# Two-layer decoder trunk with a mixture of experts: 22 places for expert weights, the residual in PSUM, and no products for the clock alone

## The chip, the cores and the metric

The kernel runs on one core of a Trainium2 chip. The metric is the device time of one launch in microseconds, as the median over runs; lower is better.

## What is computed

The input is 256 tokens of width 1024 in float32. Each of two layers adds three gated token mixers (a short convolution, latent attention with rotary keys, stick-breaking attention) to the residual, and after that a mixture of 32 experts, of which each token uses two out of one group of eight. The mixers share one input projection; the experts are full float32.

```python
def hybrid_layer(x, ...):
    h = rms_norm(x, attn_norm)
    proj = h @ w_in                                   # 1024 x 6560
    y_a = short_conv_mixer(...); y_b = mla_mixer(...); y_c = stick_breaking_mixer(...)
    merged = gates[:, :, 0] * y_a + gates[:, :, 1] * y_b + gates[:, :, 2] * y_c
    x = x + merged @ w_o
    h2 = rms_norm(x, ffn_norm)
    return x + hierarchical_moe(h2, ...)

def hierarchical_moe(h, w_rg, b_rg, w_re, b_re, w_g, w_u, w_d):
    g_w, g_idx = lax.top_k(softmax(h @ w_rg + b_rg), 1)          # 1 of 4 groups
    e_w, e_idx = lax.top_k(softmax(logits of that group), 2)     # 2 of its 8 experts
    e_w = e_w / sum(e_w)
    for e in range(32):
        out += combine[:, e] * ((silu(h @ w_g[e]) * (h @ w_u[e])) @ w_d[e])
```

The result is the RMS norm of x after both layers, times `final_norm`.

## The kernel before, in words

Everything is written engine by engine, each with its own list of instructions; semaphores tie them together. Lines are those of the kernel before.

**Weights.** SP (L528) walks one list of units in a fixed order (`unit_list`, L188) and issues one DMA for each, mostly 1 MB: the columns of `w_in`, the mixers' output weights, the four units of `w_o`, then for each of 8 quads of experts four gate units (`eg`), four up units (`eu`) and four down units (`ed`), 96 MB of experts a layer. A unit goes to the place that comes free first (`slots_of_units`, L237), and SP waits there (L590) for the product that last reads that place. There are 14 places in `ring`, and for expert units alone 6 spare ones that lie over mixer tiles which are dead by then (`spare_from`, L233, names the product from which each may be written).

**PSUM and order.** `make_plan` (L117) hands out the 8 PSUM banks in the order of PE's program, and counts which product may be waited for (`wait_pe`) and which read frees a bank (`wait_read`).

**Output projection and router.** PE multiplies `merged` with `w_o` into 4 banks of 512 columns (L949); VectorE adds each to the residual `xs` (`add_tile`, L1250). A tile's eight 128-column pieces are turned by PE (`turn_x`, L680) and copied to `hT` with the norm's gain by VectorE and ScalarE; the router's product reads `hT` (`route_tile`, L689). The row norm comes from ScalarE's squares (`squares`, L1058) and four small steps on VectorE (`row_scale`, L1266). `keep_awake` (L644) then puts 18 products of the identity on PE, while VectorE chooses group and experts with some 20 small steps up to `member` (L1560). PE ranks the tokens within each expert (L964 to L969), VectorE makes the selection matrices (`slots_of`, L1593), ScalarE has meanwhile written the scaled rows `xn` (L1193).

**Experts.** For each quad PE gathers 32 tokens for each of 4 experts (L982), turns the weighted selection (L989), makes gate and up products (L734, four column groups of the array at once), turns them (L743), makes the down products (L1012) and scatters them into four banks that accumulate over all quads (L1024). In the first quad VectorE also queues the blocks of experts with more than 32 tokens (`queue_blocks`, L1616); these are worked off after quad 3 (`further_blocks`, L746), with their weights loaded again (L568). In the last quad `keep_awake` puts 16 products of the identity (L1004) ahead of the wait for the down units. At the end the four banks are added to `xs`, and the next layer turns `xs` (or the final norm is taken).

**Mixers.** Of these the change touches the scores of stick-breaking attention (L830, contraction over 64 rows) and two products with values (L887, L926, 64 columns of output).

## Time and profile before

| | us |
|---|---|
| median of 3 runs (1047.78 to 1050.42) | 1049.3 |
| the profiled execution | 1045.74 |
| its span, from the first to the last instruction | 1044.0 |
| PE busy, of the span | 953.1 (91%) |
| VectorE busy | 365.4 (35%) |
| ScalarE busy | 181.4 (17%) |
| HBM read | 283.77 MB, 273 GB/s over the span |

PE's busy time is high everywhere because records of products that run side by side, or wait inside the array, count as busy. The DMA share by slices says more: it is low while the mixers run, and full while the experts run. A float32 product leaves two records on PE, a transpose one; `128*32` in a row is a product that uses 32 of the array's 128 columns.

### The profile page before, as it was taken

The page shows a single profiled execution, that of the slowest core. Times are in us where ns is not written, and L with a number is a line of the kernel's source. Part 1 is how long each engine was busy: PE and PEld are TensorE (multiplying, and loading weights), DVE is VectorE, ACT ScalarE, POOL GpSimd, SP SyncE. Part 2 cuts the span into 40 slices and gives each one's busy share as a digit, 9 for nine tenths or more (in the row PEclk, how much of TensorE's full clock was granted, in tenths as well). Part 3 has the DMA queues.
Part 4 walks back from the last instruction along what each step waited for, and adds up shares of the span by engine and source line. Part 5 has one row for each costly group of instructions (what it writes and reads, how often), then busy time and mean ns, then how long its engine had stood idle before and what let it go on. Part 6 is the DMA issues. An engine that isn't in the chain of part 4 may idle for free.

```text
span 1044.0 us, 14357 instructions
## 1 busy us (share of the span) xinstructions
PE 953.1 (91%) x6196; PEld 672.3 (64%) x6196; DVE 365.4 (35%) x671; ACT 181.4 (17%) x428; POOL 14.4 (1%) x44
## 2 busy tenths in 40 slices
PE   8999999999988988897899999999999988877765
PEld 5788787888564544553548887888884744444433
DVE  2123633873244130321130416548643342211103
ACT  3140103110031110111120401121101311110102
POOL 0000000000000000000000000000000000000000
PEclk9999999999998997998999999999999989998989
DMA  9974226442559999999999142444533699999993
GB/s 269 352 267 161 81 88 235 161 180 105 199 238 373 422 424 423 424 422 424 410 269 390 57 160 81 158 165 161 202 139 143 245 422 422 422 424 422 424 422 162
DMA packets 78496, 285.78 MB, mean 274 GB/s; under 512 B 20320, under 2 KB 22368, under 8 KB 53472
## 3 DMA queue, kind: packets, MB, share of 16 engines
q1 hardware_dynamic: 78432, 284.84, 69.5%
q8 instruction: 50, 0.82, 0.3%
q14 instruction: 14, 0.11, 0.0%
HBM read 283.77 MB, written 1.05 MB: 273 GB/s over the span
## 4 chain that ended last, share of the span: by engine, by line
PE 75%; DMA 16%; DVE 4%; issue 2%; ACT 1%; SPq 1%; DVEq 0%; ACTq 0%
PE bank L662 29%; PE bank L722 8%; DMA area<-in_w_exp_down 8%; PE bank L949 5%; DMA ring<-in_w_exp_down 5%; PE bank L734 5%; PE bank L676 5%; PE bank L1012 4%; PE bank L1024 4%; PE bank L982 3%; DMA hT<-in_w_exp_up 3%; DVE area L1642 2%; PE bank L901 1%; PE bank L868 1%; PE bank L694 1%
## 5 line engine op out<-in xcount | busy, mean ns | idle before, releaser
L662 PE MATMUL bank<-hT,ring 128*128 128x256 f32 x1408 | 308.9, 379 | 0.0
L662 PEld LDWEIGHTS bank<-hT,ring 128*128 128x128 f32 x1408 | 266.9, 190 | 37.9 <-issue 1.9
L734 PE MATMUL bank<-ring,area 128*32 128x256 f32 x1408 | 122.5, 389 | 9.1 <-DMA hT<-in_w_exp_up 4.6
L734 PE MATMUL bank<-area 128*32 128x256 f32 x544 | 100.1, 393 | 7.6 <-DMA ring<-in_w_exp_up 5.4
L734 PEld LDWEIGHTS bank<-ring,area 128*32 128x32 f32 x1408 | 61.1, 112 | 42.6 <-issue 14.1
L722 PE MATMUL bank<-area,ring 128*128 128x256 f32 x384 | 86.5, 379 | 0.0
L1012 PE MATMUL bank<-ring,area 128*32 128x512 f32 x368 | 65.2, 662 | 19.1 <-DMA area<-in_w_exp_down 8.8
L1024 PE MATMUL bank<-area 128*128 128x512 f32 x128 | 64.3, 649 | 19.9 <-issue 19.9
L1299 DVE RECIPROCAL area<-area 128x512 f32<-128x512 f32 x24 | 80.5, 3353 | 0.8
L722 PEld LDWEIGHTS bank<-area,ring 128*128 128x128 f32 x384 | 73.0, 190 | 9.9
L982 PEld LDWEIGHTS bank<-area 128*128 128x128 f32 x512 | 61.1, 196 | 9.0 <-issue 9.0
L1024 PEld LDWEIGHTS bank<-area 128*128 128x128 f32 x128 | 25.1, 206 | 60.9 <-issue 60.9
L982 PE MATMUL bank<-area 128*128 128x128 f32 x512 | 61.6, 280 | 1.8 <-issue 1.8
L734 PEld LDWEIGHTS bank<-area 128*32 128x32 f32 x544 | 45.8, 113 | 20.4 <-issue 11.8
L949 PE MATMUL bank<-ring,area 128*128 128x512 f32 x128 | 56.1, 593 | 0.0
L1641 DVE TENSOR_SCALAR area<-area 128x256 f32<-128x256 f32 x16 | 4.7, 295 | 140.6 <-ACT area L1213 140.6
L676 PE MATMUL bank<-ring,area 128*128 128x416 f32 (+1 forms) x128 | 50.6, 553 | 3.1 <-DMA ring<-in_w_in 1.7
L1096 ACT ACTIVATE area<-bank,nbg 128x256 f32<-128x256 f32 x48 | 20.1, 469 | 172.8 <-PE bank L662 149.4
L1012 PEld LDWEIGHTS bank<-ring,area 128*32 128x32 f32 x368 | 16.5, 119 | 51.1 <-issue 41.7
L1012 PE MATMUL bank<-area 128*32 128x512 f32 x128 | 48.8, 640 | 0.0
L1204 ACT ACTIVATE area<-bank,gains 128x128 f32<-128x128 f32 x64 | 18.3, 369 | 156.3 <-PE bank L982 156.3
L949 PEld LDWEIGHTS bank<-ring,area 128*128 128x128 f32 x128 | 24.0, 190 | 27.8 <-issue 27.7
(263 smaller groups left out, 827.3 us busy)
## 6 DMA issues: line engine op xcount, KB each, us to landing
ring<-in_w_in SPq DMA_DIRECT2D x48, 1024.0 KB, 9.9
ring<-in_w_exp_down SPq DMA_DIRECT2D x47, 1024.0 KB, 19.0
ring<-in_w_exp_gate SPq DMA_DIRECT2D x45, 1024.0 KB, 21.8
ring<-in_w_exp_up SPq DMA_DIRECT2D x45, 1024.0 KB, 20.5
area<-in_w_exp_gate SPq DMA_DIRECT2D x18, 1024.0 KB, 18.2
area<-in_w_exp_up SPq DMA_DIRECT2D x16, 1024.0 KB, 25.0
area<-in_w_exp_down SPq DMA_DIRECT2D x16, 1024.0 KB, 24.5
ring<-in_w_o SPq DMA_DIRECT2D x8, 1024.0 KB, 6.8
```

The source lines that it names most:

```text
L662: mm = pe.matmul(ps[:, b * T:(b + 1) * T], w[c // HC][:, c % HC, c0:c0 + P], hT[:, c, :], start=c == 0, stop=c == DC - 1)
L676: mm = pe.matmul(ps[:, 0:w[0].shape[2]], hraw[:, c, t * P:(t + 1) * P], w[c // HC][:, c % HC, :], start=c == 0, stop=c == DC - 1)
L722: mm = pe.matmul(ps[:, bb * T:(bb + 1) * T], w[c // 2][:, c % 2, m * P:(m + 1) * P], src[:, c, :], start=c == 0, stop=c == CB - 1)
L734: mm = pe.matmul(ps[mine, 0:FE], xe[:, c, mine], in_unit(name, l, QE * pr + e)[:, c, :], start=c == 0, stop=c == DC - 1, skip_group_check= ...
L949: mm = pe.matmul(ps[:, :], merged[:, c, t * P:(t + 1) * P], w[:, c % 2, hh * 512:(hh + 1) * 512], start=c == 0, stop=c == DC - 1)
L982: mm = pe.matmul(ps[:, cc * P:(cc + 1) * P], xn[:, t, c * P:(c + 1) * P], Pq[pr % 2][:, t, :, :], start=t == 0, stop=t == TT - 1)
L1012: mm = pe.matmul(ps[e * SLOTS:(e + 1) * SLOTS, :], aT[:, c, 1, e * SLOTS:(e + 1) * SLOTS], down_unit("ed", l, QE * pr + e)[:, c, hh * 512: ...
L1024: mm = pe.matmul(B("moe", l, j)[:, :], sS[:, t * P:(t + 1) * P], yS[:, hh * 512:(hh + 1) * 512], start=pr == 0, stop=pr == QUADS - 1, skip ...
L1096: ins = act.activation(sig[:, n % 2, bb * T:(bb + 1) * T], B("gate", l, b, j)[:, bb * T:(bb + 1) * T], ACT.Exp, scale=-1.0, bias=nbg[l][:, ...
L1204: ins = act.activation(xe[:, c, :], B("gather", l, pr, 1)[:, cc * P:(cc + 1) * P], ACT.Copy, scale=gains[l][:, 1, c:c + 1])
L1299: link(dve.reciprocal(s, s))
L1642: link(dve.reciprocal(a, a))
```

## The change

1. **Places.** 22 places for expert units: `SPARES` goes from 6 to 8. One new spare lies on the part of `area` that held `vs` and `Pq`, free from product `("pT", l, 5)`; the other is `xs` itself, free from a new step `("keep", l, 0)` and `xn`, and not used by the last quad's units. Other tiles move for it: `xe` shares `yS`, `PW` has one buffer instead of two.
2. **Residual in PSUM.** After the router four products of the identity with `xs` (512 columns each) start the four scatter banks, and every scatter adds to them. At the layer's end VectorE copies the banks to `xs` (in the last layer times `final_norm`) instead of adding.
3. **Output projection** in 8 blocks of 256 columns with `w_o` loaded by blocks of columns; after each block's addition two transposes, a copy and two router products. The gain is multiplied into the router weights once (`wr_ready`), and all copies are VectorE's. Each `w_o` unit is freed by its own block.
4. **Router choice** by counting for each entry how many beat it (`places`): 12 instead of 20 small steps up to `member`; the steps for the combining weights follow `slots_of(0)`. The row norm takes three small steps instead of four.
5. **Quads.** The turn of the selection follows the gate products. In the last quad the down units are loaded in halves of columns (8 DMAs of 0.5 MB), and each half is multiplied and scattered by itself.
6. **Mixers.** Score products of two banks alternate between the two halves of the array's rows, value products between the two halves of its columns.
7. `keep_awake` stays only ahead of the first input; the 18 and 16 products of the identity are gone.

```diff
-AWAKE_FIRST, AWAKE_ROUTE, AWAKE_LAST = 8, 18, 16
+WO_BLOCKS = 4
+WB = D // WO_BLOCKS
+AWAKE_FIRST = 8
-SPARES = 6
+SPARES = 8
+XS_SPARE = 7
+KEEP_ORDER = (1, 2, 3, 0)
+def turned_in(n):
+    return () if n < 2 else (0, 1) if n == 2 else (n - 1,)
...
+        for n in range(2 * WO_BLOCKS):
+            for m in turned_in(n):
+                p.place(("tr2", l, m), "dve", 2)
+            p.place(("wo", l, n), "dve", n % 2)
+        p.place(("route", l, 0), "dve", 3)
+        p.place(("tr2", l, 2 * WO_BLOCKS - 1), "dve", 2)
+        p.place(("route", l, 1), "dve", 4)
+        for j in KEEP_ORDER:
+            p.step(("keep", l, j), p.last[4 + j])
+        p.place(("rank", l), "dve", 2)
...
     if name == "wo":
-        return ("wo", l, 3)
+        return ("wo", l, 2 * i + 1)
...
-    return (("s", l, 5), ("kT", l, 3), ("pvm", l, 1), ("wo", l, 0), ("wo", l, 3), ("route", l))[k]
+    return (("s", l, 5), ("kT", l, 3), ("pvm", l, 1), ("wo", l, 0), ("wo", l, 2 * WO_BLOCKS - 1), ("route", l, 1), ("pT", l, 5), ("keep", l, 0))[k]
...
+                    if taken[n][1][0] == "keep":
+                        sp.wait_ge(xn_ready, TT * (l + 1))
...
+                        sp.dma_start(gain_cp[l][:], A["ffn_norm"][l].rearrange("(c p) -> p c", p=P)).then_inc(s, 16)
...
+                elif name == "wo":
+                    dst, src = block_unit(name, l, i), w_o[l, :, WB * i:WB * (i + 1)].rearrange("(c p) n -> p c n", p=P)
...
+                elif in_halves(name, i):
+                    if i < E - 1:
+                        continue
+                    for hh in range(2):
+                        cols = slice(hh * 512, (hh + 1) * 512)
+                        for e in range(E - QE, E):
+                            sp.dma_start(down_unit(name, l, e)[:, :, cols],
+                                         A["w_exp_down"][l, e].rearrange("(p c) n -> p c n", c=FC)[:, :, cols]).then_inc(half_landed[hh], 16)
+                    continue
...
+                for js in ((0, 2), (1, 3), (4, 5)):
...
+                    for i in range(per):
+                        for j in js:
+                            h = head_at((2 * j if j < 4 else 4 * (j - 4)) + i)
...
+                wait_merged(pe, l, 1, 2)
+                wait_unit(pe, "wo", l, 0)
+                for n in range(TT):
+                    wo_block(l, n, range(DC - 2))
+                wait_merged(pe, l, 1, 3)
+                for n in range(TT):
+                    wo_block(l, n, range(DC - 2, DC))
+                pe.wait_ge(wr_ready, l + 1)
+                for n in range(TT, 2 * WO_BLOCKS):
+                    if n % TT == 0:
+                        wait_unit(pe, "wo", l, n // TT)
+                    wo_block(l, n, range(HC))
+                    for m in turned_in(n):
+                        turn_block(l, m)
+                    wo_block(l, n, range(HC, DC))
+                    for m in turned_in(n):
+                        route_block(l, m)
+                wait_read(pe, "wo", l, 2 * WO_BLOCKS - 2)
+                turn_block(l, 2 * WO_BLOCKS - 1)
+                route_block(l, 2 * WO_BLOCKS - 1)
+                for j in KEEP_ORDER:
...
+                    pe.matmul(bank[4 + j][:, :], ident[:], xs[:, j // 2, (j % 2) * 512:(j % 2) * 512 + 512],
+                              start=True, stop=False, skip_group_check=True).then_inc(pe_done, 1)
-                ps = begin("rank", l)
-                keep_awake(ps, AWAKE_ROUTE)
...
-                    if pr == QUADS - 1:
-                        keep_awake(begin("down", l, pr, 0), AWAKE_LAST)
...
+                    else:
+                        for hh in range(2):
+                            pe.wait_ge(half_landed[hh], 16 * QE * (l + 1))
+                            down(l, pr, hh)
+                            for t in range(TT):
+                                scatter(l, pr, t, hh)
...
+                def places(dst, diff, v, n):
+                    link(dve.tensor_tensor(diff, v.unsqueeze(2)..., v.unsqueeze(3)..., ALU.subtract))
+                    link(dve.tensor_tensor(diff, diff, beats[:, 0:n, 0:n]..., ALU.is_ge))
+                    link(dve.tensor_reduce(dst, diff, AX.X, ALU.add))
```

How the change stands in the order of two engines follows. First SP, from the first expert unit of layer 0 to the first loads that wait for a product of the experts; `area`, `hT` and `xs` are spare places, `ring` the 14 others. Before:

```order
L590 DMA area<-in_w_exp_gate 128x2048 x2
L590 DMA ring<-in_w_exp_gate 128x2048 x2
L590 DMA ring<-in_w_exp_up 128x2048 x2
L590 DMA area<-in_w_exp_up 128x2048
L590 DMA ring<-in_w_exp_up 128x2048
L590 DMA ring<-in_w_exp_down 128x2048 x4
L590 DMA ring<-in_w_exp_gate 128x2048
L590 DMA area<-in_w_exp_gate 128x2048
L590 DMA ring<-in_w_exp_gate 128x2048 x2
L590 DMA ring<-in_w_exp_up 128x2048 x2
L590 DMA area<-in_w_exp_up 128x2048
L590 DMA hT<-in_w_exp_up 128x2048
```

And now:

```order
L641 DMA area<-in_w_exp_gate 128x2048 x2
L641 DMA ring<-in_w_exp_gate 128x2048 x2
L641 DMA ring<-in_w_exp_up 128x2048 x2
L641 DMA area<-in_w_exp_up 128x2048 x2
L641 DMA ring<-in_w_exp_down 128x2048 x4
L641 DMA ring<-in_w_exp_gate 128x2048 x2
L641 DMA area<-in_w_exp_gate 128x2048
L641 DMA ring<-in_w_exp_gate 128x2048
L641 DMA ring<-in_w_exp_up 128x2048 x3
L641 DMA area<-in_w_exp_up 128x2048
L641 DMA hT<-in_w_exp_down 128x2048
L641 DMA xs<-in_w_exp_down 128x2048
```

The rows hold 20 units before and 22 now; the next unit on either list waits for the gate products of the first quad.

Then PE, from the last half block of the output projection to the ranks (`ident` x `xs` of 128x512 is the residual's way into PSUM). Before:

```order
L949 MATMUL bank<-ring,area 128x512 x4
L694 MATMUL bank<-wr,hT 128x36 x8
L949 MATMUL bank<-ring,area 128x512 x4
L686 MATMUL bank<-ident,xs 128x128 x8
L694 MATMUL bank<-wr,hT 128x36 x8
L648 MATMUL bank<-ident 128x128 x18
L964 MATMUL bank<-member,before_h 128x32
```

And now:

```order
L745 MATMUL bank<-ring,area 128x256 x4
L757 MATMUL bank<-ident,xs 128x128 x2
L745 MATMUL bank<-ring,area 128x256 x4
L766 MATMUL bank<-wr,hT 128x36 x2
L757 MATMUL bank<-ident,xs 128x128 x2
L766 MATMUL bank<-wr,hT 128x36 x2
L1062 MATMUL bank<-xs,ident 128x512 x4
L1069 MATMUL bank<-member,before_h 128x32
```

Behind the last block of the projection stand 4 transposes and router products instead of 16, and the four products that carry the residual stand where the 18 of `keep_awake` stood.

## Rows read from the trace of the kernel before

**Rows 1.** The page's 40 slices: granted clock of TensorE, and busy share of the DMA engines.

```profile
PEclk9999999999998997998999999999999989998989
...
DMA  9974226442559999999999142444533699999993
```

**Rows 2.** The chain that ended last: start us, us, what (records).

```profile
35.00 27.64 PE bank L662 x128
...
266.86 20.60 PE bank L949 x48
...
515.54 3.64 PE bank L1012 x32
...
520.03 3.67 PE bank L1024 x8
...
527.12 13.97 PE bank L676 x32
...
1001.52 26.16 DMA ring<-in_w_exp_down
...
1027.93 3.64 PE bank L1012 x32
...
1032.42 3.69 PE bank L1024 x8
```

**Rows 3.** Timeline of SP's DMA issues: start us, us, line, transfer, count.

```profile
297.03 0.80 SPq L590 DMA_DIRECT2D ring<-in_w_exp_gate  x2
...
315.15 1.12 SPq L590 DMA_DIRECT2D ring<-in_w_exp_down  x2
...
369.59 0.36 SPq L568 DMA_DIRECT2D ring<-in_w_exp_gate  x1
...
833.65 0.80 SPq L590 DMA_DIRECT2D ring<-in_w_exp_down  x2
```

**Rows 4.** Stretches of time: length, busy us by engine, then clock, DMA share, GB/s.

```profile
314.00:315.00 1.00, 1.00 (x26) 0.61 (x20) 0.00 (x0) 0.00 (x0) 0.00 (x0) 1.00 0.11 33
...
340.00:440.00 100.00, 88.16 (x845) 48.63 (x840) 22.80 (x52) 13.52 (x36) 3.04 (x8) 0.91 1.01 423
...
540.00:560.00 20.00, 20.00 (x72) 13.43 (x71) 3.16 (x4) 1.57 (x3) 0.00 (x0) 1.00 1.05 389
```

**Rows 5.** Timeline of the router of layer 0, and one 256-column step of VectorE.

```profile
300.06 3.94 ACT L1193 ACTIVATE area<-xs,nst 128x1024 f32<-128x1024 f32 x2
...
301.16 4.26 PE L648 MATMUL bank<-ident 128*128 128x128 f32 x36
...
301.43 0.42 DVE L1541 SCALAR_TENSOR_TENSOR area<-bank,nst,rbias 128x36 f32<-128x36 f32 x2 [1.39 <-PE bank L694]
...
305.93 0.22 DVE L1560 TENSOR_TENSOR member<-area 128x64 bf16<-128x64 f32 x1
...
307.47 3.81 PE L982 MATMUL bank<-area 128*128 128x128 f32 x32 [0.89 <-issue]
...
1023.61 0.42 DVE L1646 TENSOR_TENSOR area<-area,bank 128x256 f32<-128x256 f32 x1
```

**Rows 6.** First quad of layer 0: scatter products in the chain, and a stretch's clock.

```profile
328.42 6.36 PE bank L1024 x8
...
327.00:328.00 1.00, 0.00 (x0) 0.00 (x0) 1.00 (x5) 0.00 (x0) 0.20 (x1) 0.51 0.97 410
```

**Rows 7.** Timeline of PE in layer 0: mixer products over half the array.

```profile
63.36 3.83 PE L830 MATMUL bank<-area 64*128 64x256 f32 x32 [0.73 <-ACT area L1077]
...
168.35 0.66 PE L887 MATMUL bank<-area 128*64 128x256 f32 x4
...
171.16 1.95 PE L704 MATMUL bank<-ident,area 128*96 128x128 f32 x16
```

**Rows 8.** Timeline of the end: last norm on VectorE, and the output's DMA.

```profile
1039.69 1.28 DVE L1662 SCALAR_TENSOR_TENSOR xs<-xs,nst,ring 128x1024 f32<-128x1024 f32 x1
...
1038.92 2.42 SPq L594 DMA_DIRECT2D out_x<-xs  x2
```

More of the change, by code:

```diff
@@ L99, in add, with step @@
         self.place(key, by, bank)
+    def step(self, key, before):
+        self.n += 1
+        self.jobs[key] = (self.n, None, None, None, before)
     def place(self, key, by, bank, before=None):
@@ L180, in make_plan @@
             p.add(("euT", l, q), "dve", 4)
-            p.add(("down", l, q, 0), "act", 4)
-            p.add(("down", l, q, 1), "dve", 4)
-        for j in range(4):
-            p.place(("moe", l, j), "dve", 4 + j, before[j])
+            for hh in range(2):
+                p.add(("down", l, q, hh), ("act", "dve")[hh], 4)
+                if q == QUADS - 1:
+                    for t in range(TT):
+                        p.place(("moe", l, 2 * t + hh), "dve", 4 + 2 * t + hh)
     return p
@@ L744, in turn_expert, with down, scatter @@
                 mm.then_inc(pe_done, 1)
+            def down(l, pr, hh):
+                ps = begin("down", l, pr, hh)
+                for c in range(FC):
+                    for e in range(QE):
+                        mm = pe.matmul(ps[e * SLOTS:(e + 1) * SLOTS, :],
+                                       aT[:, c, 1, e * SLOTS:(e + 1) * SLOTS],
+                                       down_unit("ed", l, QE * pr + e)[:, c, hh * 512:(hh + 1) * 512],
+                                       start=c == 0, stop=c == FC - 1, skip_group_check=True)
+                mm.then_inc(pe_done, 1)
+            def scatter(l, pr, t, hh):
+                j = 2 * t + hh
+                wait_read(pe, "sT", l, pr)
+                wait_read(pe, "down", l, pr, hh)
+                mm = pe.matmul(B("moe", l, j)[:, :], sS[:, t * P:(t + 1) * P],
+                               yS[:, hh * 512:(hh + 1) * 512],
+                               start=False, stop=pr == QUADS - 1, skip_group_check=True)
+                if pr == QUADS - 1:
+                    mm.then_inc(pe_done, 1)
             def further_blocks(l):
@@ L1185, in _ @@
                 gates(l, 1, range(1, 4))
[L1188 to L1190 removed]
+                for n in range(2 * WO_BLOCKS):
+                    block_squares(l, n)
                 for t in range(TT):
@@ L1561, in by_group @@
                                              group.unsqueeze(3).to_broadcast([P, TT, NG, EPG]), ALU.mult)
-                group_less, group_exp, group, group_tmp = (r4[:, i, :, :] for i in range(4))
-                chosen, less, first, tmp, rest, second, both, pair, weight = (r8[:, i, :, :] for i in range(9))
-                top_group, top, gap, gap_exp, denom, norm, recip, mark_at = (r1[:, i, :] for i in range(8))
-                link(dve.tensor_reduce(top_group, lg[:, :, 0:NG], AX.X, ALU.max))
@@ new lines, in _ @@
+                group_less, group_exp, group, group_place = (r4[:, i, :, :] for i in range(4))
+                chosen, place, less, second, pair, weight = (r8[:, i, :, :] for i in range(6))
+                top_group, top, gap, gap_exp, denom, norm, recip = (r1[:, i, :] for i in range(7))
+                places(group_place, d4[:, :, :, :], lg[:, :, 0:NG], NG)
+                dve.tensor_scalar(group, group_place, 0.0, None, ALU.is_equal)
+                link(dve.scalar_tensor_tensor(out=comb[:, :, :].rearrange("p t (g e) -> p t g e", g=NG),
+                                              in0=group_place.unsqueeze(3).to_broadcast([P, TT, NG, EPG]), scalar=0.0,
+                                              in1=lg[:, :, NG:].rearrange("p t (g e) -> p t g e", g=NG), op0=ALU.is_equal, op1=ALU.mult))
@@ new lines, in _ @@
+                link(dve.tensor_reduce(chosen, comb[:, :, :].rearrange("p t (g e) -> p t e g", g=NG), AX.X, ALU.add))
+                places(place, d8[:, :, :, :], chosen, EPG)
+                link(dve.tensor_scalar(second, place, 2.0, None, ALU.is_lt))
+                by_group(second, member[:, :, :]).then_inc(member_ready, 1)
+                dve.tensor_reduce(top, chosen, AX.X, ALU.max)
+                link(dve.tensor_reduce(top_group, lg[:, :, 0:NG], AX.X, ALU.max))
+                dve.tensor_tensor(less, chosen, bc(top, EPG), ALU.subtract)
@@ L1603, in _ @@
                 slots_of(0)
+                dve.tensor_tensor(group_less, lg[:, :, 0:NG], bc(top_group, NG), ALU.subtract)
+                dve.tensor_scalar(second, place, 1.0, None, ALU.is_equal)
+                link(dve.scalar_tensor_tensor(out=weight, in0=place, scalar=1.0, in1=less, op0=ALU.is_equal, op1=ALU.mult))
+                dve.tensor_reduce(gap, weight, AX.X, ALU.add).then_inc(rt_a, 1)
                 dve.wait_ge(rt_b, l + 1)
```

398 lines of the change are left out of this document (207 added, 191 removed).

## Prediction

> **What bounds the kernel now.** I read the slices first. While the experts run (slices 12 to 21 and 32 to 38, counted from 0) the DMA engines are full, and TensorE's clock dips [rows 1]; in the mixers the DMA engines idle and PE is dense. The chain of waits says the same: in the mixers it runs through PE, and each expert stage ends with a down unit that lands, after which PE makes down products, scatters, and goes on [rows 2]. So an expert stage is a question of bytes. SP's timeline shows when they start: in layer 0 six loads go out from 297.03, as soon as the output projection frees its places, and then nothing until the first gate products free four more at 315.15 [rows 3]; at 314 to 315 the DMA share is 0.11 [rows 4]. All places are full then: 20 of the layer's 96 units are there, 76 are not. From here the share stays at 1.01 and 423 GB/s [rows 4], which is 2.48 us for a 1.0486 MB unit. 76 units are 188 us; in layer 1 the last one lands at 1001.52 + 26.16 = 1027.68 [rows 2], 194.0 us after 833.65 [rows 3], the rest being half a unit of norm gains and the start and end of the stream. In layer 0 it is 200 us (515.3, just ahead of the products at 515.54 [rows 2]), with three more units for the further block [rows 3]. The reader is to see that **the moment T of the first gate products, and the number of units already there at T, set the end of each stage**, not PE's speed in between.
>
> **The change, part by part**, for one layer.
>
> *Two more places.* 22 units are there at T, if the last two get in: the `xs` place waits for `xn`, and 2.48 us later its unit is in; below `xn` ends 9 us ahead of T. So 74 units instead of 76: **-4.95 us**. If only one gets in: -2.5.
>
> *When T comes.* I count from W, the start of the output projection (266.86 [rows 2]). Before: 30.2 us to its end X at 297.03 [rows 3], 10.4 to the first gather (307.47 [rows 5]), 7.7 to T: 48.3. After: 256 columns cost 27.64 / 64 = 0.432 us [rows 2], so the 64 half-size products take 27.6, as the 32 of 512 columns did. The other 30.2 - 27.5 = 2.7 us were 8 transposes and 8 router products; now 14 and 12 stand ahead of X, 4.3 us, and one transpose waits 0.55 us for a copy: W to X 32.4. Behind X: an addition and a copy of 256 columns (0.42 each [rows 5]) with two transposes between them, ScalarE's last squares and the three norm steps beside them, the logits at some 2.7 us. Before, `member` came 4.72 us after the logits began (301.43 to 306.15 [rows 5]) with 20 steps behind the two logits, 0.215 each; 12 steps, three of them on 128 elements, are 2.8, so `member` at X + 5.5. The four residual products cost 0.86 each (a scatter product has the same shape: 3.67 us for four [rows 2]) and run from X + 1.9 to X + 5.4, beside these steps: they cost nothing, and without that cover 3.4 us. Rank and selection took 1.3 us (306.15 to 307.47 [rows 5]) and stay: gather at X + 6.9. `xn` (3.94 us [rows 5]) starts a microsecond earlier against X than it did and ends at X + 5.7, ahead of the gather. From gather to T 7.7 as before: the turn of the selection has gone behind the gate products, 0.4 us, but the steps for the weights now stand ahead of VectorE's first copy of gathered tokens and give that back. T = W + 32.4 + 6.9 + 7.7 = 47.0: **-1.3 us**, between 0 and -3.
>
> *Mixers move W.* The scores take 3.83 us [rows 7]; end to end their 16 products would be 8 x 0.432 + 8 x 0.216 = 5.2, so some overlap is there already. Bounds: nothing, and half of 5.2, which is -1.2; I take -0.6. The value products take 2.81 us (168.35 to 171.16 [rows 7]) for the same columns, near the half already: -0.2, twice. **-1.0 us**, between 0 and -1.7.
>
> *Halves of the last down units.* Their runs are 2 KB long instead of 8. The nearest rows are the `w_in` units, with such runs, at 389 GB/s, against 423 [rows 4]: 4.19 MB take 10.8 instead of 9.9 us, **+0.9**. By the Trainium skill (DMA: Bandwidth & Descriptors, Specifications) runs from 512 B on move at full rate; by that this term is nothing and the sum 2 us lower. The trace's own rate decides for me. The second halves land 5.4 us after the first ones; in that time PE makes the first down products (1.82), ScalarE's copy (0.7) and two scatters (1.7) pass.
>
> *From the last landing on.* Before: 0.25 + 3.64 + 0.85 + 3.69 = 8.4 us from 1027.68 to the last scatter's end at 1036.11 [rows 2]. After: 0.25 + 1.82 + 0.85 + 1.72 = 4.65: **-3.8 us**, in both layers. In layer 0 what comes behind (copies, turning `xs`, first product at 527.12 [rows 2]) keeps its length, with copies in place of additions. At the very end 7.9 us follow the last scatter, to the span's end at 1044.0; the last norm's 1.28 us step and the output's DMA [rows 8] stay in similar form and one small step goes: **-0.4**.
>
> *No products for the clock.* In the first quad of layer 0 PE waits, the clock reads 0.51 [rows 6], the lower of its two levels (1.2 of 2.4 GHz), and four scatters take 6.36 us where 3.67 is usual [rows 2, 6]. In the middle of a stage that is free, as DMA sets the end. Two places are not: the router, where the residual products now stand in for the 18 that took 4.26 us [rows 5], and the last quad, where PE waits for up units with nothing to fill it. If its products run at the lower level from there, the down products start some 2.3 us late; I take half: **+1.2 us** a layer, between 0 and +4.6 (all 4.65 us of the tail doubled).
>
> *Costs nothing:* the gain's product with the router weights (VectorE, early, long ahead of use); the small gain load, 1024 pieces of 4 bytes on SP's queue ahead of `ks`, which PE needs some 14 us after `qs`; `w_o` by 1 KB runs, in a stretch where the DMA engines are half idle [rows 1]; one buffer of `PW`, whose next product has a whole quad.
>
> **Sum.** A layer: -4.95 - 1.3 - 1.0 + 0.9 - 3.8 + 1.2 = -8.95; two of them and the end -18.3. Against the profiled execution's 1045.74 us that is 1027.4. The median of the runs shown is 1049.3, 3.6 us above it, 0.3%; I put the change on a median's scale and predict **1029 us**, between 1027.4 and 1031.0.
>
> **The rivals.**
>
> *PE becomes the bound.* With fewer bytes to wait for, PE may end later than DMA, in layer 0 above all, where the further block takes PE's time. For: 88 of 100 us busy at 340 to 440 [rows 4]. Against: DMA is full all along there; 12% room, against 2.5% fewer bytes, and each quad loses two waits. Then the two places bring half: +5, 1034 us.
>
> *The clock stays low through the router and the tail (the slower side).* Place: from the last router products to T. Residual products, gather and gate products are 3.4 + 3.8 + 3.7 us at the full level [rows 2, 5]; at half of it T comes 10.8 us later, and the tail's 4.65 us double: 15.4 a layer, against 10.1 gained without the clock's term, so +10 in all: 1058 us. It decides if the clock falls for more than about two thirds of both stretches. Against: PE waits less than a microsecond at a time there. The Trainium skill (TensorE: Matmul & The Clock Gate, Loop structure matters more than you think) says that products after a long wait for a transfer run cold, which speaks for this in the last quad, and not in the router.
>
> *The change doesn't do what it says.* The `xs` unit comes too late for T, or pairs of products don't overlap: the first loses 2.5, the second 1.0 a layer: 1036 us.
>
> **How the numbers follow.** My case 0.75, PE as bound 0.12, not as it says 0.08, low clock 0.05. My case with every term at its better end is 9 us lower (a layer: 1.7 from T, 0.7, 0.9 and 1.2), 1020; with every term at its worse end, which asks for all of them at once, 16 higher (1.3, 1.0, 2.5 and 3.4 a layer), 1045. I keep 1018 to 1040, which also holds the rivals at 1034 and 1036. About 0.3% is what a measurement of this kernel can tell from no change, 3 us. All cases but the slow clock lie below that; a part of that one lies near no change. Faster 0.94, same 0.02, slower 0.04.
>
> **What would show it.** In the profile after: 22 expert loads ahead of the first wait for gate products, and T to the last landing some 4 us shorter; gather 7 us after the projection's end; four scatters split around the second down half; clock at 1.0 from projection to T. I am wrong if PE, not a landing, ends the stages, or if T is not earlier.

## The result, and the profile after

The changed kernel takes **1040.39 us** (median of 4 runs, 1039.84 to 1040.77) beside 1049.26 for the kernel before: a ratio of 0.9919 [0.9903, 0.9935]. It is faster, by 8.9 us where 20 were forecast, and 0.4 us above the upper end of the range. Its profiled execution took 1040.77 us with a span of 1039.1; that of before 1045.74 and 1044.0. So 4.9 us of span went, where the sum had 18.3.

The span cut at the points that the prediction used (W, the start of the output projection; T, the first load that waits for the first quad's gate products) shows where. All times in us. The column of the kernel before is from [rows 2, 3], from the same chain in layer 1 (`qs` products at 552.70, projection at 784.54) and from the span; the last column is a later experiment, `e4_both_clock`, which stands here for comparison.

| stretch | before | after | difference | forecast | e4_both_clock, difference |
|---|---|---|---|---|---|
| start to the `qs` products | 35.00 | 37.46 | +2.46 | 0 | -0.13 |
| layer 0, on to W | 231.86 | 233.47 | +1.61 | -1.0 | -1.06 |
| layer 0, W to T | 48.29 | 47.92 | -0.37 | -1.3 | -1.30 |
| layer 0, T to layer 1's first product | 211.97 | 206.47 | -5.50 | -6.65 | -6.40 |
| layer 1, to its `qs` products | 25.58 | 25.58 | 0 | 0 | 0 |
| layer 1, on to W | 231.84 | 230.80 | -1.04 | -1.0 | -1.03 |
| layer 1, W to T | 49.11 | 52.49 | +3.38 | -1.3 | -2.13 |
| layer 1, T to the end | 210.35 | 204.91 | -5.44 | -7.05 | -6.85 |
| sum | 1044.0 | 1039.1 | -4.9 | -18.3 | -18.9 |

The two expert stages gave most of what was forecast, and layer 1's mixers all of it. What is missing lies at the start, ahead of W in layer 0, and between W and T.

SP's timeline of the changed kernel (start us, us, line, transfer) answers to [rows 3]:

```profile
309.71 0.33 SPq L641 DMA_DIRECT2D xs<-in_w_exp_down  x1
318.85 0.80 SPq L641 DMA_DIRECT2D ring<-in_w_exp_down  x2
...
820.49 0.33 SPq L641 DMA_DIRECT2D xs<-in_w_exp_down  x1
834.19 0.81 SPq L641 DMA_DIRECT2D ring<-in_w_exp_down  x2
```

The 22nd unit, into `xs`, goes out 9.1 and 13.7 us ahead of T and so is there in time. T itself is the second row of each pair: in layer 1 it is no earlier than before (833.65), though the projection started 2.8 us earlier.

PE's timeline of the changed kernel shows why (the bracket is the idle time ahead of a row, and what ended it):

```profile
65.82 2.89 PE L926 MATMUL bank<-area 64*128 64x256 f32 x32 [0.73 <-ACT area L1184]
...
270.93 2.40 PE L745 MATMUL bank<-ring,area 128*128 128x256 f32 x10 [2.66 <-DVE area L1431]
...
310.68 2.02 PE L1087 MATMUL bank<-area 128*128 128x128 f32 x16 [0.89 <-issue]
313.14 2.05 PE L1087 MATMUL bank<-area 128*128 128x128 f32 x16 [0.44 <-DVE area L1743]
...
820.40 0.18 PE L1074 MATMUL bank<-member,ones_h 128*128 128x32 bf16 x1
824.02 6.52 PE L1087 MATMUL bank<-area 128*128 128x128 f32 x32 [3.45 <-DVE area L1743]
```

L1087 is the gather, L1743 VectorE's copy of the experts' counts, L1431 the read of a mixer's projection (`y`). Neither step makes anything that the first of the waiting products multiply. The reader is to see a wait for a **bank**: a product may write a PSUM bank only when the last step that reads the bank's old content is done. VectorE's timeline of the same execution says why these reads come late:

```profile
266.71 3.35 DVE L1422 RECIPROCAL area<-area 128x512 f32<-128x512 f32 x1
270.09 0.69 DVE L1431 TENSOR_TENSOR area<-area,bank 128x512 f32<-128x512 f32 x1
...
310.09 0.49 DVE L1724 TENSOR_TENSOR area<-iot,area 128x128 f32<-128x128 f32 x2
...
312.50 0.48 DVE L1724 TENSOR_TENSOR area<-iot,area 128x128 f32<-128x128 f32 x2
312.91 0.18 DVE L1743 COPY area<-bank 128x32 f32<-128x32 f32 x1
```

The change puts the ranks by hand into bank 2 (`p.place(("rank", l), "dve", 2)`). The quads' banks go round by a counter; by the table of banks, number 2 is the second gather bank of layer 0 and the first of layer 1. The last reader of the ranks, the copy of the counts, stands behind the chain of steps for the weights and the second quad's selection (310.58 to 312.91 above): steps that the change moved there, behind `slots_of(0)`. In the same way `wo` block n stands in bank n % 2; in layer 0 bank 0 still holds `y` of branch 1, part 3, which is read behind a reciprocal of 3.35 us.

The other part of the loss is the clock. Windows of the changed kernel (length, busy us of PE, PEld, DVE, ACT, POOL with counts, granted clock, DMA share, GB/s):

```profile
10.00:15.00 5.00, 4.81 (x8) 2.06 (x9) 1.78 (x8) 4.79 (x15) 0.00 (x0) 0.66 1.05 405
...
820.00:824.00 4.00, 0.57 (x7) 0.26 (x6) 3.12 (x21) 0.41 (x3) 0.49 (x2) 0.86 1.00 416
824.00:828.00 4.00, 3.98 (x19) 4.00 (x20) 0.19 (x1) 0.00 (x0) 0.39 (x2) 0.50 0.55 231
...
1014.00:1016.00 2.00, 1.99 (x20) 1.19 (x24) 0.00 (x0) 0.00 (x0) 0.00 (x0) 0.51 1.05 386
1016.00:1018.00 2.00, 2.00 (x22) 0.83 (x14) 0.00 (x0) 0.00 (x0) 0.00 (x0) 0.64 1.04 384
```

Three stretches run at the lower of the two levels (1.2 of 2.4 GHz) behind an idle one: the first products after the first landing (1.99 us idle ahead), layer 1's gather (6.52 us where [rows 5] have 3.81), and the up products of the last quad. At the start 1.7 of the 2.46 us are the clock (the first products of L727 take 15.67 us, the same ones 13.97 in the kernel before), and 0.8 a later first landing.

The chain that ended last, in the last quad of the changed kernel, answers to the end of [rows 2]:

```profile
988.15 25.61 DMA area<-in_w_exp_up
...
1014.01 3.60 PE bank L807 x32
...
1018.83 1.76 DVE area L1770
...
1021.62 1.97 PE bank L824 x16
...
1024.35 1.96 PE bank L835 x4
1026.31 1.90 PE bank L824 x16
...
1029.07 1.11 PE bank L835 x2
```

The last landing that counts is now that of the **up** units (1013.76). From there the chain runs through PE, ScalarE and VectorE without a wait for a down half: the first half block of up products (1.9 us at the full level) takes 3.60, VectorE's reciprocal 1.76, then first half, scatter, second half, scatter.

### The profile page after: what moved, and what is told of

The parts are those of the page before. It is cut to its first block, busy times and chain, and to the rows that moved or that the text cites. A ratio compares the mean times of both kernels' runs of the same rounds, so it can differ in the third digit from the quotient of the medians.

```text
span 1039.1 us, 14480 instructions
## 1 busy us (share of the span) xinstructions
PE 948.2 (91%) x6204; PEld 677.9 (65%) x6204; DVE 368.8 (35%) x668; ACT 184.4 (18%) x436; POOL 14.4 (1%) x44
## 4 chain that ended last, share of the span: by engine, by line
PE 76%; DMA 14%; DVE 7%; ACT 1%; issue 1%; SPq 1%; DVEq 0%; ACTq 0%
PE bank L713 29%; PE bank L795 8%; PE bank L807 7%; DMA ring<-in_w_exp_up 6%; PE bank L745 5%; DMA area<-in_w_exp_up 5%; PE bank L727 5%; PE bank L1087 4%; PE bank L835 4%; PE bank L824 3%; DMA ring<-in_w_exp_down 3%; DVE area L1770 2%; PE bank L1000 1%; PE bank L965 1%; PE bank L777 1%
## 5 line engine op out<-in xcount | busy, mean ns | idle before, releaser
L807 PE MATMUL bank<-ring,area 128*32 128x256 f32 x1328 | 127.5, 400 | 18.1 <-DMA ring<-in_w_exp_up 13.6
L807 PEld LDWEIGHTS bank<-ring,area 128*32 128x32 f32 x1328 | 62.4, 114 | 49.4 <-issue 24.7
L1087 PEld LDWEIGHTS bank<-area 128*128 128x128 f32 x512 | 63.6, 203 | 12.8 <-issue 12.2
L835 PE MATMUL bank<-area 128*128 128x512 f32 x128 | 61.1, 614 | 9.1 <-DVE area L1783 7.5
L1087 PE MATMUL bank<-area 128*128 128x128 f32 x512 | 64.3, 287 | 4.8 <-DVE area L1743 3.9
L745 PE MATMUL bank<-ring,area 128*128 128x256 f32 x256 | 60.4, 383 | 2.7 <-DVE area L1431 2.7
L727 PE MATMUL bank<-ring,area 128*128 128x416 f32 (+1 forms) x128 | 52.3, 568 | 3.6 <-DMA ring<-in_w_in 2.0
L745 PEld LDWEIGHTS bank<-ring,area 128*128 128x128 f32 x256 | 46.6, 190 | 8.9 <-issue 3.0
L727 PEld LDWEIGHTS bank<-ring,area 128*128 128x128 f32 x128 | 24.7, 195 | 29.1 <-issue 28.9
L824 PE MATMUL bank<-area 128*32 128x512 f32 x96 | 35.8, 685 | 4.8 <-DMA ring<-in_w_exp_down 3.5
```

The costliest lines, as they stand in the source:

```text
L727: mm = pe.matmul(ps[:, 0:w[0].shape[2]], hraw[:, c, t * P:(t + 1) * P], w[c // HC][:, c % HC, :], start=c == 0, stop=c == DC - 1)
L745: mm = pe.matmul(ps[:, 0:WB], merged[:, c, t * P:(t + 1) * P], block_unit("wo", l, k)[:, c, :], start=c == 0, stop=c == DC - 1)
L807: mm = pe.matmul(ps[mine, 0:FE], xe[:, c, mine], in_unit(name, l, QE * pr + e)[:, c, :], start=c == 0, stop=c == DC - 1, skip_group_check= ...
L824: mm = pe.matmul(ps[e * SLOTS:(e + 1) * SLOTS, :], aT[:, c, 1, e * SLOTS:(e + 1) * SLOTS], down_unit("ed", l, QE * pr + e)[:, c, hh * 512: ...
L835: mm = pe.matmul(B("moe", l, j)[:, :], sS[:, t * P:(t + 1) * P], yS[:, hh * 512:(hh + 1) * 512], start=False, stop=pr == QUADS - 1, skip_g ...
L1087: mm = pe.matmul(ps[:, cc * P:(cc + 1) * P], xn[:, t, c * P:(c + 1) * P], Pq[pr % 2][:, t, :, :], start=t == 0, stop=t == TT - 1)
```

## The experiments

Four kernels ran on one chip in each of three sets, beside the kernel before, whose medians there were 1049.59, 1048.65 and 1048.35 us. "e4" below is `e4_both_clock`.

**e1_rank: the ranks in another bank.**

```diff
-        p.place(("rank", l), "dve", 2)
+        p.place(("rank", l), "dve", l)
```

> The changed kernel with the ranks' bank moved: the table of banks puts them into the bank of layer 0's, or layer 1's, first turned scatter weights (0 and 1) and no longer into bank 2, which is the second gather bank of layer 0 and the first of layer 1. Theory: the gather waits for VectorE's copy of the counts out of that bank, which stands behind the whole chain of the weights. Layer 1: the slots stand at 821.36 and the gather starts at 824.02, so 2.66 us go, and with TensorE idle for under 1 us ahead of it the 32 products take 4.1 and not 6.5 us: 5.1 us. Layer 0: the gather's second half starts at 312.6 in place of 313.14: 0.4 us. Sum 5.5: 1034.9 us on a median of 1040.4. Rival (the loads are still under way at that time, so an earlier gather lets nothing land earlier): 1040.4. Second rival (the gather's clock is low from the router's short products and not from the wait): 1040.4 - 3.1 = 1037.3.

Measured: 1032.92 us (1031.84 to 1035.36), ratio 0.9852 [0.983, 0.9874]. The gather starts 1.17 us behind the rank products in both layers (3.73 in layer 1 of the changed kernel), and from its start to the turn of the selection behind the gate products 7.33 us pass (8.04 in layer 0 of the changed kernel, as the wait lay between its halves). The loads go out earlier and the end moves with them, so the first rival falls. The gather of layer 1 runs at the full level here and in all eight profiles without the wait, which speaks against the second rival; but e2_wo below shows that it can do so with the wait too. The gain is 7.5 us where 5.5 were expected; in the profile the start, at the full level here, gives 2.2 more and layer 0's last up products, also at the full level, 1.5, while layer 0's projection, at the lower one behind the wait for bank 0, takes 1.7.

**e2_wo: the first two projection blocks in other banks.**

```diff
-            p.place(("wo", l, n), "dve", n % 2)
+            p.place(("wo", l, n), "dve", n % 2 if n >= TT else 5 + n)
```

> The changed kernel with the first two blocks of the output projection in banks 5 and 6; the others alternate between 0 and 1 as before. Theory: in layer 0 bank 0 holds the last block of branch 1's projection until VectorE has read it behind a reciprocal of 3.35 us, and TensorE idles for 2.66 us. The first 12 products of the two blocks need nothing of that branch; at 0.24 us each they take 2.9 us and so fill the wait but for some 0.5 us, in which the product with branch 1's last part is written. 2.2 us go in layer 0, none in layer 1, where there is no such wait: 1038.2 us on a median of 1040.4. Rival (the wait only moves to the products with branch 1's last part, whose operand is written after the same read, and they are reached no sooner): 1040.4.

Measured: 1032.34 us (1031.09 to 1035.52), ratio 0.985 [0.9827, 0.9872]: far more than the 2.2 us expected. In the profile, `qs` to W is 230.81 us in both layers, so the wait of 2.66 us is gone and the 12 products filled it. The other gain is again clock, by chance: the start is not slow, layer 1's last up products aren't, and layer 1's gather isn't, though this kernel still waits for the ranks' bank. PE's timeline:

```profile
818.67 3.81 PE L1087 MATMUL bank<-area 128*128 128x128 f32 x32 [3.45 <-DVE area L1743]
```

The same idle time as in the changed kernel's row, 3.45 us, and this time the clock did not fall.

**e3_both: both.** The two edits above together.

> Both tables of banks as in the two runs before. Theory: the two waits are in different places of the path, so the gains add up: 7.7 us, 1032.7 us on a median of 1040.4, and it is faster than both kernels. The layer's loads then start again at 3.0 us earlier than in the changed kernel in layer 0 and 5 in layer 1. Rival (what starts earlier meets a bound of the transfers): 1036 or more.

Measured: 1028.78 us (1027.40 to 1032.39), ratio 0.9818 [0.9793, 0.9844]. That is 3.9 us less than expected. The profile has T at W + 46.97 and 46.98, the forecast's 47.0. That the two gains add up stands by the rows; by the medians each run also carries its own falls of the clock.

**e4_both_clock: products for the clock ahead of the last quad's up units.**

```diff
+                    if pr == QUADS - 1:
+                        keep_awake(begin("eu", l, pr), 14)
                     for e in range(QE):
                         wait_unit(pe, "eu", l, QE * pr + e)
```

> As the run before it, with 14 products of the identity (128x128) ahead of the last quad's wait for its up units, into the bank that the up products overwrite. Theory: TensorE idles there for 3.3 us in layer 0 and 4.4 in layer 1, and the up products then run for 4 us at a granted clock of 0.51 to 0.64; at 1.00 from the start they take 1.8 us less in each layer, and the last quad ends by as much earlier, as its down halves have landed or land within that: 3.6 us against the run before, 1029.1 us if that one gives 1032.7. Rival (the halves' landing is the bound of the last quad): within 1 us of the run before. Second rival (the products delay the up products, since the wait is shorter than they are): slower than the run before by 1 to 3 us.

Measured: **1026.85 us** (1026.00 to 1026.98), ratio 0.9785 [0.9767, 0.9804]. It is the fastest but for the like kernel g2_count below, and the spread of its runs is 1 us where e3_both has 5. The gain on e3_both is 1.9 us and not 3.6; in e3's profiled execution layer 0's up products ran at the full level anyway, and whether they did so in its other executions is not shown. Chain of e4, in layer 0 and in the last quad, and SP's timeline with T in both layers:

```profile
265.67 8.63 PE bank L745 x40
...
1001.74 1.93 PE bank L807 x32
...
1007.68 1.97 PE bank L824 x16
...
1010.42 1.96 PE bank L835 x4
1012.37 1.90 PE bank L824 x16
...
1015.13 1.11 PE bank L835 x2
```

```profile
312.66 0.80 SPq L641 DMA_DIRECT2D ring<-in_w_exp_down  x2
...
821.60 0.80 SPq L641 DMA_DIRECT2D ring<-in_w_exp_down  x2
```

T is W + 46.99 and W + 46.98 (W of layer 1 is 774.62). From the first up product to the first down product pass 5.94 us, where the changed kernel took 7.61 (layer 1).

**f1_after_again: the changed kernel once more.**

> The changed kernel once more, on another chip, beside three others. Theory: what lies between its 1040.4 us and the 1028.8 us of the kernel with both banks moved are 5.8 us of waits for the two banks, which are there in every execution (2.8 before the projection, 0.4 and 2.6 before the gathers), and some 6 us in which the granted clock fell to half after an idle stretch, which is there in some executions and not in others (start, layer 1's gather, the last quad's up products): median between 1032.6 and 1038, with more than 2 us between its runs. Rival (the clock falls by the kernel's own order, every time): 1040.4 again, and the profile shows the same three stretches at the lower level.

Measured: 1039.05 us (1037.82 to 1040.25), above the theory's interval and below the rival's number. The profile decides between them: its start runs at the full level (34.99 us) and so does layer 1's gather, while layer 0's projection behind the wait for bank 0 does not (34.48 us from W to its end, where 32.88 were), nor both layers' up products (7.56 and 8.21 us up to the first down product). The window on that projection:

```profile
266.00:280.00 14.00, 10.93 (x44) 9.16 (x45) 4.24 (x6) 1.61 (x6) 0.00 (x0) 0.88 0.57 213
```

So the falls aren't in the same places every time, as the rival wanted; but there are always some, which the interval did not allow for. Each idle stretch on the path is a chance to lose 1.5 to 2.7 us behind it.

**f4_clock: the 14 products alone, banks as in the change.** The edit of e4_both_clock on the changed kernel.

> The changed kernel with the 14 products alone, both banks as in the change. Theory: the waits for the banks stay (5.8 us) and the up products run at the full clock in both layers, 1.5 us each that the profiled execution of the changed kernel lost: 3 us faster than the changed kernel in this call, and 5 to 8 us slower than with the banks moved, 1032 to 1035. Rival (the lower clock in the last quad is hidden behind the halves' landing): same as the changed kernel in this call.

Measured: 1034.26 us (1034.09 to 1034.87), 4.8 us faster than f1_after_again on the same chip. The first down product follows the first up product by 5.94 us in both layers. Against e4 it is 7.4 us slower: by the profiles 2.7 ahead of W in layer 0, 0.9 and 2.8 from W to T, 0.7 at the start. The first three are the price of the two banks with the clock at 1.00: 6.4 us.

**f2_places: e4 with the two new places undone.**

```diff
-        places = RING if name not in EXPERT_UNITS else RING + XS_SPARE if name == "fg" or i >= QE * (QUADS - 1) else RING + SPARES
+        places = RING if name not in EXPERT_UNITS else RING + 6
```

> The kernel with both banks moved and 14 products ahead of the last quad's up units, with the two new places for units undone: each layer has 20 units there at T and not 22. Theory (T and the units there at T set the end of each stage): two units of 2.48 us land later in each layer, 4.5 to 4.95 us each as T to the last up units shows (184.5 before, 180 with the places): 9 to 9.9 us slower than with them, 1036 to 1037 us against 1026.9. Rival (the stage ends by TensorE's cadence of quads and the loads are ahead of it): within 2 us of 1026.9.

Measured: 1036.66 us (1036.31 to 1038.79), 9.8 us slower than e4. T to the last quad's up products grows from 186.75 to 191.07 in layer 0 and from 180.27 to 184.96 in layer 1 (counted from the turn of the selection): 4.3 and 4.7 us, where the forecast had 4.95. The rest is the start, 0.6 us longer in this profile, and nothing else in the span moves by more than 0.1. T and the units there at T do set the stage.

**f3_whole: e4 with the last down units whole.**

```diff
-            return name == "ed" and i >= QE * (QUADS - 1)
+            return False
...
+                        for e in range(QE):
+                            wait_unit(pe, "ed", l, QE * pr + e)
                         for hh in range(2):
-                            pe.wait_ge(half_landed[hh], 16 * QE * (l + 1))
                             down(l, pr, hh)
```

> The kernel with both banks moved and 14 products ahead of the last quad's up units, with the last four down units loaded whole again and waited for together; scatters still stand behind each half's products. Theory: the down products wait for the last landing, 9.9 us behind that of the up units, where they now start 5.9 us behind it: 3.5 to 4 us less 0.5 for the faster transfer of whole rows and the wait that goes: 2.5 to 4 us a layer, 5 to 8 us in all, 1032 to 1035. Rival (TensorE and VectorE are the bound of the last quad, and the halves bring nothing): within 1 us of 1026.9.

Measured: 1038.67 us (1037.70 to 1039.70), 11.8 us slower than e4; 5 to 8 were expected. The chain shows what was left out:

```profile
989.80 26.80 DMA area<-in_w_exp_down
...
1016.84 3.68 PE bank L824 x16
...
1021.28 1.95 PE bank L835 x4
1023.24 1.90 PE bank L824 x16
```

The first half's down products, idle ahead of them for the landing, take 3.68 us where the second half's take 1.90: the lower level again, now that no products stand ahead of this wait.

**g1_order: f3_whole in the order of before.** Both down halves, then the four scatters, and VectorE's copy of the second half ahead of the final copies.

> The kernel of f3_whole (both banks moved, 14 products ahead of the last quad's up units, last down units whole) with the order of before in the last quad: both halves' down products, then the four scatters, and VectorE's copy of the second half ahead of the final copies. Theory: f3_whole cost 11.8 us more than the kernel with halves, where 5 to 8 were expected, because its order of products and scatters made TensorE wait once more for a copy behind the last landing: last landing to last scatter were 9.4 us where before had 8.4. 1.0 to 1.5 us a layer come back: 1035.7 to 1036.7 on a median of 1038.7. The rest, 8.9 to 9.8 us, is what the halves bring against the order of before. Rival (the order costs nothing, the halves alone bring it all): 1038.7.

Measured: 1034.89 us (1032.79 to 1035.89), 3.8 us faster than f3_whole; 2 to 3 were expected. From T to the next layer's first product and to the end it takes 208.8 and 206.8 us (f3_whole 210.6 and 208.8; e4 205.6 and 203.5). So the halves with their order bring 3.2 us a layer over whole units in the order of before, of which 1.7 to 2.1 are the clock (the down products take 5.31 us in its chain in layer 1 and 5.70 in layer 0; 3.64 in [rows 2], where the 16 products for the clock stood ahead).

The traces of g1_order and e4 also show the transfer's price. The last quad's windows, of g1_order with whole rows and of e4 with half rows:

```profile
1008.00:1010.00 2.00, 2.00 (x36) 1.09 (x30) 0.16 (x1) 0.38 (x1) 0.00 (x0) 1.00 1.00 418
```

```profile
1004.00:1006.00 2.00, 1.98 (x33) 0.94 (x32) 1.40 (x2) 0.38 (x1) 0.00 (x0) 1.00 1.05 384
```

418 GB/s in runs of 8 KB, 384 in runs of 2 KB, with the queue full in both (424 and 388 over the 10 us from 998). The forecast's rate (389) holds. The Trainium skill (DMA: Bandwidth & Descriptors, Specifications) puts full rate at transfers from 512 B on; these two rates do not agree with it. The lower rate did not matter to the time, as no down half is waited for.

**g2_count: the copy of the counts moved, the bank left.** e4 with the ranks in bank 2 again, and L1743 on VectorE right behind L1715, which reads the ranks.

> The kernel of e4_both_clock with the ranks back in bank 2, and the copy of the counts moved on VectorE to right behind the step that reads the ranks. Theory: it was the place of that copy behind the weights' chain, by way of the bank, that held the gathers. With the copy early the bank is free by the time the slots stand, at the price of one copy of 0.18 us ahead of them: within 1 us of 1026.9, gather of layer 1 at most 1.6 us behind the rank products. Rival (the bank matters in another way, by the bank's neighbours): the gather of layer 1 again some 3.7 us behind the rank products, and 3 us slower than 1026.9.

Measured: 1026.57 us (1026.30 to 1026.83), the same as e4. The gather starts 1.27 us behind the rank products in both layers. So the bank's number as such has nothing to it: what held the gather is the last read of the bank, at a late place in VectorE's list. Either end of the pair can be moved.

**g3_scores: the scores bank after bank.** e4 with each bank's score products in a row again, in the changed order of banks (0, 2, 1, 3, 4, 5).

> The kernel of e4_both_clock with the scores' products bank after bank again, no longer two heads alternating between two banks (the order of the banks stays). Theory: the alternating pairs overlap, 3.83 to 2.89 us as the trace shows, in both layers: 1.9 us slower than 1026.9, qs to projection 231.75 where it is 230.81. Rival (the gain of 1.0 in the mixers comes from the value products or elsewhere): 230.81 again.

Measured: 1027.49 us (1027.34 to 1028.71); `qs` to W is 231.32 us in both layers, 0.5 longer and not 0.94. PE's timeline of g3_scores and of e4:

```profile
63.68 3.41 PE L925 MATMUL bank<-area 64*128 64x256 f32 x32 [0.73 <-ACT area L1184]
```

```profile
63.23 2.89 PE L926 MATMUL bank<-area 64*128 64x256 f32 x32 [0.73 <-ACT area L1186]
```

Of the 0.94 us from 3.83 [rows 7] to 2.89, the alternation gives 0.52. The 0.42 from 3.83 to 3.41 came with the rest of the change to the scores, and by the code that is the order of the banks alone. In it each bank works on the other half of the rows than the bank ahead of it: five changes of the half among the 16 products, where the kernel before has three and the alternation has 15. No run has the old order with the new pairs.

**g4_before: the kernel before, a second profile.**

> The kernel before, for a second profile. Theory: its runs spread over 5 us (1045.3 to 1050.5) since its clock also falls after idle stretches in some executions and not in others; the first profile, 3.5 us under the median of its runs, had few. This one is at 1045 to 1050, and what it has more than the first stands in stretches at the lower clock behind an idle one, in the last quads and the further block's neighbourhood or at the start. Rival (the spread comes from the transfers): the expert stages differ by the same amount with the clock alike.

Measured: 1049.24 us (1046.14 to 1052.58, 10 runs). The profiled execution was the fastest of them, 1046.14, with a span of 1044.4 and W at 266.99 (266.86 in [rows 2]); stage by stage it is the first profile again. What its slower executions have more is therefore not seen, and whether it is the clock stays open.

## Why the prediction was wrong

**The step that failed is T = W + 47.0**, in what it left out. The prediction summed the durations of the steps from W to the gather, and asked of each step what data it needs. It did not ask of each product which bank it writes, who reads that bank last, and what stands ahead of that read. It had the gather 6.9 us behind the projection's end; in the changed kernel the gather's second half starts 9.3 us behind it in layer 0, and the whole gather 9.4 us in layer 1. It bounded the term between 0 and -3 us, and layer 1 shows +3.38. "I am wrong if T is not earlier" came true there. The moved weights' steps were in the prediction, as something that "gives back" 0.4 us; that the copy of the counts stands behind them, and that the gather's bank hangs on it, was not. With the wait out of the way T is W + 46.99 and 46.98, in e4_both_clock. The omission cost 0.9 us in layer 0 and 2.8 in layer 1. The same omission at W itself, where in layer 0 the mixers' last bank is also the projection's first, cost 2.7 us. Together 6.4 us. The span came out 13.4 us above the sum: these 6.4, then 2.7 for the gather at the lower level behind the bank's wait, 2.5 at the start and 2.8 in the two expert stages, less some 1 us that came better than forecast.

**The clock was priced in the wrong places.** The prediction gave it 1.2 us a layer, for the last quad; there, the up products of the changed kernel took 1.4 to 2.3 us more than at the full level in all four last quads of its two profiles. In e1, e2 and e3, which have no products for the clock either, three last quads of six ran at the full level; over all ten the mean is 1.2 us, so this size was right. It gave nothing for the start, and for the router only a rival at 0.05, against which it held that PE "waits less than a microsecond at a time there". The trace of the kernel before speaks against that argument. In the router of its layer 1 PE idles for 0.85 and 0.34 us between short products, and then runs at the lower level; the 18 products of the identity take 5.42 us, where 4.26 stand in [rows 5], and the ranks wait for them (a row of the chain, and a window; g4_before shows the same):

```profile
819.33 5.42 PE bank L648 x36
...
819.00:821.00 2.00, 2.00 (x11) 2.00 (x11) 1.36 (x8) 2.00 (x2) 0.00 (x0) 0.50 1.01 426
```

In the changed kernel the bank's wait made the idle time 3.45 us, and behind it the gather once took 2.7 us more and three times (e2_wo, f1_after_again, f4_clock) nothing; the projection behind the wait of 2.66 us took 1.6 to 1.7 more in two profiles (f1_after_again, e1_rank) and not in two others. The Trainium skill (TensorE: Matmul & The Clock Gate, Loop structure matters more than you think) puts a long wait for a transfer between products down as what makes them run cold: the last quad agrees, with 4.43 us of waiting for the up units and a clock of 0.51 behind it. Of the ten last quads the three that kept the full level had waited 3.2 us and the seven others 3.3 to 5.9; but behind the 2.66 and the 3.45 us of the two banks the clock did either. What decides behind a given wait is not shown by these runs. The two losses are linked, as the bank's waits are what made two of the idle stretches.

**What held.** The two places: 4.3 and 4.7 us in the rows of f2_places, 4.95 forecast. The mixers: 1.04 and, without the bank, 1.06, for 1.0; the scores gave 0.94 of it where 0.6 was taken, the value products next to nothing (2.75 us for 2.81) where 0.2 was taken twice. From the up units' landing to the last scatter the forecast has 10.8 + 4.65 = 15.45 us at the full clock; e4 has 15.6 (1001.50 to 1017.09). But the way there is another one than the prediction's: it had the last half's landing set the end, and in the chain it is the up units' landing and PE, ScalarE and VectorE behind it, with the halves there in time. "I am wrong if PE, not a landing, ends the stages" came true for the last 15 us of a stage; before them, f2_places shows that the transfers rule. The halves were taken too high: against the kernel before, T to the last scatter in layer 1 is 7.0 us shorter in e4 (195.5 for 202.5), of which 4.7 are the places, and the 2.3 that are left stand against a forecast of 3.8 - 0.9 = 2.9. The end's -0.4 did not come: 8.0 us follow the last scatter in e4, where it was 7.9.

**The rivals.** PE as the bound over the whole stage fell with f2_places. That the change doesn't do what it says fell with SP's rows: 22 units are there at T. The low clock through router and tail came true in part, in layer 1's gather and the last quads, and for 5.8 us (2.7, 1.4 and 1.7 in the profiled execution) instead of the 31 us of that rival.

Put together: with the two banks moved and the clock held, the span falls by 18.9 us against the 18.3 of the sum, and the median is 1026.85 against 1029. Part of that closeness is luck. The sum holds 2.4 us for a clock that e4 does not lose; against it the two expert stages fell 2.9 us short of the sum without that term, and T came 0.8 us earlier than forecast in layer 1, because the kernel before had lost as much there in its router. With that said, the sum priced the change as it could be, and not the program that was written.

What stays open: why the clock falls behind one idle stretch and not behind another of the same length, and what makes the slower executions of the kernel before.

## What to carry to other kernels

Where a bank (or any buffer) is handed out by hand beside a counter that goes round, write down for each the last reader and the next writer, and look at what stands ahead of that reader on its engine: a copy that nobody hurries for can hold the critical product, and the timeline shows it as a wait whose releaser makes none of the operands. The Trainium skill (Perfetto Trace Analysis, Optimizing Tensor Performance, Matmuls) asks for independent groups of products to rotate through different banks, so that one group's read runs beside the next group's products. The trace agrees: here the moves of two tables' numbers were worth 6.4 us by the rows at the full clock. Products that only hold the clock pay while TensorE waits for a landing and the work behind the landing is on the path: 14 of them took 1.9 us off the median and brought the spread from 5 us to 1. They must not outlast the wait: in layer 0 of e4 they stand in the chain (3.14 us ahead of the last up products), and in layer 1 of the kernel before the 18 in the router held the ranks back, where the gather starts 1.83 us behind `member` and in layer 0 1.32.

## What was not expected of the hardware

- The same wait of 3.45 us, ahead of the same products, was followed by a clock of 0.50 in one execution and of 1.00 in three.
- Pairs of score products over 64 rows that alternate between two banks and the two halves of the rows overlap beyond what two products one after the other do: 3.41 us to 2.89 for the same 16 products.
- With the DMA queue full, runs of 2 KB moved 384 GB/s and runs of 8 KB 418 in the last quads of two kernels.
